# Token order of two projections, and the wait of the spatial mixing, in a two-layer encoder trunk

**Profiler page.** How to read it: one execution, slowest core, us unless ns; L and a number is a source line. 1 busy time by engine, 2 the same in 40 slices (tenths; PEclk the granted TensorE clock), 3 DMA queues, 4 the chain that set the end, 5 groups by cost and what they waited for, 6 DMA issues and landing times.

```text
span 3486.6 us, 69564 instructions; the slowest of 8 cores (3463.6 to 3486.6 us)
## 1 busy us (share of the span) xinstructions
PE 3407.9 (98%) x21298; PEld 1698.9 (49%) x21298; DVE 1792.2 (51%) x3603; ACT 1570.9 (45%) x3003; POOL 228.0 (7%) x422
## 2 busy tenths in 40 slices
PE   6999999999999999999999999999999999999998
PEld 3455544444555555444444555444445555554443
DVE  3326763465555655445523267435655555554555
ACT  4523324565566666333330143245656666652222
POOL 2101110000000000001100011000010000000111
PEclk9999999999999999999999999999999999999999
DMA  7641055568775757754454201555596757666344
GB/s 177 185 103 37 31 106 118 126 133 179 192 174 161 182 154 172 192 141 164 139 139 103 67 31 43 122 105 130 131 211 172 190 152 174 157 161 184 146 164 153
DMA packets 339538, 488.30 MB, mean 140 GB/s; under 512 B 55056, under 2 KB 265200, under 8 KB 336880
## 3 DMA queue, kind: packets, MB, share of 16 engines
q1 hardware_dynamic: 254160, 416.62, 41.2%
q0 software_dynamic: 85024, 67.25, 14.1%
HBM read 416.77 MB, written 134.25 MB: 158 GB/s over the span
## 4 chain that ended last, share of the span: by engine, by line
PE 87%; DMA 5%; DVE 4%; issue 2%; SPq 1%; ACT 1%; DVEq 0%; POOL 0%; ACTq 0%; POOLq 0%
PE ps L816 18%; PE ps L838 15%; PE ps L827 9%; PE ps L830 6%; PE ps L1025 6%; PE ps L801 6%; PE ps L807 4%; PE ps L930 3%; PE ps L804 3%; PE ps L834 3%; PE ps L811 3%; PE ps L981 3%; PE ps L963 2%; DMA sb<-x 2%; PE ps L1001 1%
## 5 line engine op out<-in xcount | busy, mean ns | idle before, releaser
L1097 ACT ACTIVATE sb<-ps 128x512 bf16<-128x512 f32 x832 | 495.7, 598 | 1193.8 <-PE ps L816 514.5
L816 PE MATMUL ps<-sb 128*128 128x512 bf16 x3072 | 726.8, 379 | 0.0
L838 PE MATMUL ps<-sb 128*128 128x512 bf16 x3072 | 699.5, 380 | 3.6 <-DMA sb<-w_in 2.9
L838 PEld LDWEIGHTS ps<-sb 128*128 128x128 bf16 x3072 | 291.5, 98 | 349.4 <-issue 30.9
L816 PEld LDWEIGHTS ps<-sb 128*128 128x128 bf16 x3072 | 295.3, 98 | 335.0 <-issue 1.4
L827 PE MATMUL ps<-sb 128*128 128x512 bf16 x1536 | 395.1, 379 | 8.4 <-DMA sb<-ys_d 8.3
L1423 DVE CUSTOM_DVE_ANT_0 sb<-ps,sb 128x360 f32<-128x360 f32 (+5 forms) x512 | 270.8, 566 | 187.4 <-PE ps L963 186.8
L1199 ACT ACTIVATE sb<-sb 128x360 bf16<-128x360 f32 (+5 forms) x512 | 314.2, 618 | 2.5 <-DVE sb L1423 2.5
L1287 DVE SCALAR_TENSOR_TENSOR sb<-sb,ps 128x512 bf16<-128x512 bf16 x256 | 175.7, 686 | 154.9 <-PE ps L827 150.8
L830 PE MATMUL ps<-sb 128*128 128x512 bf16 x1024 | 241.9, 379 | 0.0
L807 PE MATMUL ps<-sb 128*128 128x512 bf16 x1024 | 233.0, 384 | 8.3 <-DVE sb L1273 5.7
(11 more groups left out here) (115 smaller groups left out, 3869.7 us busy)
## 6 DMA issues: line engine op xcount, KB each, us to landing
sb<-ys_d SPq DMA_DIRECT2D x208, 512.0 KB, 5.3
sb<-x SPq DMA_DIRECT2D x96, 512.0 KB, 4.6
sb<-hc_d SPq DMA_DIRECT2D x64, 540.0 KB, 10.0
ys_d<-sb SPq DMA_DIRECT2D x64, 512.0 KB, 3.4
sb<-w_in POOLq DMA_DIRECT2D x24, 1024.0 KB, 14.0
acc_d<-sb SPq DMA_DIRECT2D x64, 256.0 KB, 3.6
sb<-acc_d SPq DMA_DIRECT2D x16, 1024.0 KB, 6.5
x<-sb SPq DMA_DIRECT2D x32, 512.0 KB, 5.5
```

The source lines that it names most:

```text
L816: ins = e.matmul(out, lhsT=wl[:, k, p["d_"] * 128:(p["d_"] + 1) * 128], rhs=hT[:, k, cols], start=(k == 0), stop=(k == 7))
L838: ins = e.matmul(out, lhsT=w[:, k, g * 128:(g + 1) * 128], rhs=hT[:, k, cols], start=(k == 0), stop=(k == 7))
L1097: e.activation(out=th[p["th"]], in_=src, func=AF.Tanh, scale=0.5).then_inc(s_za, 1)
```

**Starting point.**

| what | before |
|---|---|
| median of 3 executions | 3486.21 us (3486.05 to 4006.49) |
| the profiled execution: its own time | 3488.11 us |
| its span, on the slowest core | 3486.6 us |
| spans of the 8 cores | 3463.6 to 3486.6 us |
| TensorE busy with matmuls | 3407.9 us, 98% of the span |
| VectorE busy | 1792.2 us, 51% |
| ScalarE busy | 1570.9 us, 45% |
| granted TensorE clock, by core | 0.995 to 0.998 of full speed |
| chain that ended last | TensorE 87%, DMA 5%, VectorE 4%, issue 2% |

**Reference program.**

```python
h = rms_norm(x, norm_g)
z = h @ w_in                                   # 1024 -> 10240 columns
a_val, qkv, c_in, d_in, br_gates, merge_logits = jnp.split(z, IN_SPLITS, axis=-1)
...
y_b = neighborhood_attention(q, k, v, rpb)     # window of 8 rows x 16 columns
...
y_d = spatial_gating(d_in, ...)                # u * (W_s norm(v) + b), in chunks of 128 tokens
ys = jnp.stack([y_a, y_b, y_c, y_d], axis=2)
ys = ys * jax.nn.silu(br_gates.reshape(B, T, N_BRANCH, BRANCH_WIDTH))
proj = jnp.einsum('btnw,nwd->btnd', ys, w_branch)
merged = jnp.sum(jax.nn.sigmoid(merge_logits...) * proj, axis=2)
return x + merged @ w_out
```

**Modification.** The matmuls of the query projection and of the attention's gate no longer read their 512 tokens tile by tile; they read them in order, as every other projection of this form does, and write the bank in order. The reordering into tiles moves to the operations that empty the bank: ScalarE's copy of a query bank reads it through a view of tiles, and VectorE's multiplication of a gate bank becomes four operations of 128 columns, one for each tile. Apart from that, the spatial mixing's matmuls wait for one count less of `s_mxd`: for the first operation of the mixing before it, which reads bank 7, and no longer for the second, which only reads `mt`.

```diff
@@ pe_group
-        elif kind in ("q", "gB"):
-            for k in range(8):
-                ins = e.matmul(out.rearrange("p (t r c) -> p t r c", t=4, r=8), lhsT=w[:, k, g * 128:(g + 1) * 128],
-                               rhs=hT[:, k, cols].rearrange("p (r t c) -> p t r c", r=8, t=4), start=(k == 0), stop=(k == 7))
@@ pe_mix
         if b or g:
-            e.wait_ge(s_mxd, 2 * (l * 32 + 4 * b + g))
+            e.wait_ge(s_mxd, 2 * (l * 32 + 4 * b + g) - 1)
@@ stage_view
         if kind in ("q", "gB"):
-            return st[su["slot"]].rearrange("p (t g x) -> p t g x", t=4, g=4)[:, :, g]
+            return st[su["slot"]].rearrange("p (t g r c) -> p t g r c", t=4, g=4, r=8)[:, :, g]
@@ bank_view
         if kind in ("q", "gB"):
-            return ap.rearrange("p (t x) -> p t x", t=4)
+            return ap.rearrange("p (r t c) -> p t r c", r=8, t=4)
@@ dve_group
         elif kind == "gB":
             e.wait_ge(s_za, p["th_a"])
             stage_free(e, p["su"])
-            e.scalar_tensor_tensor(out=stage_view(p["su"], kind, g), in0=bank_view(th[p["th"]], kind), scalar=1.0, in1=bank_view(src, kind),
-                                   op0=ALU.add, op1=ALU.mult).then_inc(s_zd, 1)
+            dst, a, z = stage_view(p["su"], kind, g), bank_view(th[p["th"]], kind), bank_view(src, kind)
+            for t in range(4):
+                ins = e.scalar_tensor_tensor(out=dst[:, t], in0=a[:, t], scalar=1.0, in1=z[:, t], op0=ALU.add, op1=ALU.mult)
+            ins.then_inc(s_zd, 1)
```

**After the run.** The edit hardly moved the run time (-0.46%).

The changed kernel takes 0.9954 of the time of the kernel before, with a 95% interval of 0.9941 to 0.9968: 16 us less (11 to 21). The forecast was 3480.5 us, about 5.6 us less, with a range that ended at 3473; the executions that the ratio rests on took 3466.85, 3470.28 and 3470.66 us. (The plain median of all six, 3488.64 us, is no measure of the change, as half of them fell into a slower state of the chip that the comparison leaves out.)

A forecast was written before the change was run, and what follows sets the result against it. The prediction took TensorE, busy for 98% of the span, to bound the kernel. From 3486.2 us it took 7.4 for the mixing's wait and added 2 for gate-bank waits and late attention scores: 3480.8; forecast 3480.5, range 3473 to 3488 us.

The forecast's parts named there:

- TensorE bounds the kernel, so only its matmul time and its waits move the end: Whole kernel: TensorE is busy for 98% of the span, so only its matmul time and waits count.
- The reading order gives nothing: Query and gate projections: 1024 matmuls keep their pace, twenty-four filling 5.34 us whether read tile by tile or otherwise.
- All 8.4 us should go: Spatial mixing's matmuls: their 26 stalls waiting for the second VectorE operation, 8.4 us in all, should vanish.
- The release comes 0.87 us earlier, more than the longest stall: Mixing's wait: skipping the second VectorE operation releases TensorE 0.87 us earlier, while no stall was over 0.7 us.
- I take 1 us off, as a few may turn into waits for a bank: Mixing's gain: 1 us taken off the 8.4 us, as a few stalls may become bank waits a little later.
- 29 us more VectorE work for the gate banks, 2 us of waits: Emptying 64 gate banks: 0.46 us more VectorE work each, 29 us, nearly all hidden; 2 us together reach the time.
- Range and chances: Whole kernel: 3473 to 3488 us; chances 0.01 faster by over 2%, 0.97 within 2%, 0.02 slower by over 2%.

**Why the prediction was wrong.**

The forecast had the right cause and about a third of its size. The main cause of the measured outcome, 16 us less, is the shortened wait of the spatial mixing: with that wait alone changed, TensorE's intervals before the 64 mixings fell from 22.0 to 6.6 us, and the mean span of the eight cores from 3475.3 to 3459.9 us. (Such an interval is the time from the start of the last matmul before a mixing to the start of the mixing's own first matmul.) Point by point:

**"TensorE bounds the kernel, so only its matmul time and its waits move the end": right.** TensorE gained 15.3 us at the mixings, and the kernel became 16 us (11 to 21) shorter; the list of TensorE's waits shows none that took them back.

**"The reading order gives nothing": right.** Twenty-four query matmuls fill 5.34 us before and after, and a median of 216 ns lies between two of them either way. With the reading order alone changed the kernel took 3485.08 us, beside the 3486 of the kernel before, and the mean span over groups of four cores at a clock of 0.994 or more was 3474.1 us beside 3474.4. The Trainium skill, in "TensorE: Matmul & The Clock Gate", section "Step-by-step: what each phase is for", puts back-to-back matmuls of 512 columns 216 ns apart at the clock of 2.4 GHz; the traces agree, at a granted clock of 0.994 or more of it.

**"All 8.4 us should go", the gain from the mixing's shortened wait: the step that failed, by its size.** The wait was worth 15.3 us. The forecast took the idle time that the list of waits shows before the mixing's matmuls (8.4 us in 26 stalls) for what the stalls cost. But the profile draws a matmul of 512 columns 379 ns long while the next one normally starts 216 ns after it (219 and 56 ns at 128 columns), and idle time is counted from the drawn end. So each stall hides about 0.16 us, and what is hidden counts as TensorE's busy time. That is why busy time fell (3403.6 to 3397.5 us, a mean of six cores) although no matmul became faster; with the wait alone changed it fell to 3398.5 us, and with the reading order alone it stayed at 3404.5. Of the 15.3 us 6.1 were hidden so, and 0.8 more lay in 13 short idle times that the list leaves out. From start to start, 39 mixings had stalled, the longest by 0.86 us where the list has 0.7. The weight loads, which aren't drawn long, had it in plain sight: 18.2 us idle in 38 times before the mixing's weights, under the name "issue", and 0.9 us after. The Trainium skill states in "Perfetto Trace Analysis", section "Tensor Engine Instruction (MATMUL, LD_WEIGHTS)", that the profiler estimates a matmul's end from the instruction's size and does not observe it. The trace agrees: the drawn ends lie behind the starts of the matmuls that follow. The 0.16 us are this trace's number.

**"The release comes 0.87 us earlier, more than the longest stall": right, and only just.** The longest stall was 0.86 us from start to start. After the change no mixing has idle time before it. The mechanism is a loop through bank 7, which TensorE fills and VectorE reads: four matmuls, the first VectorE operation (begins 0.63 us after their start, 0.75 us long), the second (0.17 us later, 0.69 us long), and 0.14 us until the next matmuls. That makes 2.38 us, and 2.39 were measured, while four matmuls of a mixing and the group of eight that follows need 1.95. Of the 39 stalled mixings 19 began 2.39 to 2.40 us after the one before; at the other 20 VectorE had begun the operations late, or paused between them, and they came 2.58 to 3.29 us after it. In each of the 39 TensorE restarted 145 to 147 ns after the second operation's end. Without the second operation the loop is about 1.5 us, and fits. Changing its length confirmed it both ways in a kernel with the old wait: with the second operation over half of its columns (425 ns for 692; half of the gating product is left out) the intervals before the mixings fell by 8.6 us and the kernel to 0.997 [0.9956, 0.9984] of its time; with one more operation of 693 ns in the loop they grew by 36.9 us and the kernel took 3520.2 us.

**"I take 1 us off, as a few may turn into waits for a bank": not seen.** TensorE's list of waits after the change has no new row of that kind.

**"29 us more VectorE work for the gate banks, 2 us of waits": too high, both.** A 128-column operation takes 280 ns, beside the forecast's 286, but four of them take 0.88 us, not the forecast's 1.14, since they overlap as well; VectorE's busy time on this line rose by 12.2 us (42.7 to 54.9). TensorE's waits for it went from 5.7 to 6.5 us. It is the mistake made at the mixing, with the other sign: where an instruction is drawn to end was taken for where the next can start.

**Range and chances.** That the time would stay within 2% held. The range of 3473 to 3488 us did not: even the forecast's whole 8.4 us, with nothing set against them, would give 3477.8 us. With the wait at its measured 15.3 us and the gate banks' waits grown by 0.8 us the sum is 3486.2 - 15.3 + 0.8 = 3471.7 us, below the range, beside executions of 3466.85 to 3470.66 us. What makes up the last one to five us, no run shows; the mean span of one kernel varies by as much from one execution to the next.

**What to carry to other kernels.**

On an engine whose instructions overlap, measure a stall from start to start against an unhindered neighbour, and not by the idle column: here the list of waits had 8.4 of 15.3 us, stalls too short for the list 0.8, and busy time held 6.1. The weight loads before the stalled matmuls show it more nearly, and an "issue" idle time on them that comes as often as the stalls is a wait, not an overhead. When one bank goes round between two engines, write down the loop's length (2.39 us here) beside the distance at which the schedule comes back to it (1.95 us), and let the wait name the last operation that reads the bank, not the last of the helper.

**What the hardware showed.**

- VectorE operations that did not wait for each other overlapped: four of 128 columns, 280 ns each, took 0.88 us, and 256 of them 54.9 us instead of the 71.7 that their durations add up to.
- VectorE began the bank's first operation 0.63 us after the start of the four 128-column matmuls that filled it, 0.25 us after the last one's drawn end (303.91 + 0.38 to 304.54 in the kernel before); in the other direction, TensorE restarted 0.14 us after VectorE's operation ended (303.08 + 0.69 to 303.91). Those two crossings were a sixth of the loop.
- The reads of 16 tokens at a time, with a jump between them, cost the matmuls nothing that can be measured: 216 ns apart, as with reads in order.
